# Expert stage written out with If/Else: a front common to all kinds, four high buffers, last down pieces by column halves

### What does this kernel compute?

```python
def _moe_swiglu(h, w_router, w_gate, w_up, w_down):     # h [256,1024], 8 experts, hidden 3584
    top_val, top_idx = lax.top_k(h @ w_router, 2)
    gates = jax.nn.softmax(top_val, axis=-1)
    ...
    sizes = jnp.bincount(flat_e, length=N_EXPERTS)
    padded = (sizes + MOE_BLOCK - 1) // MOE_BLOCK * MOE_BLOCK
    ...
    def expert_block(args):
        xb, e = args
        return (jax.nn.silu(xb @ w_gate[e]) * (xb @ w_up[e])) @ w_down[e]
    ys = lax.map(expert_block, (xs, blk_e)).reshape(cap, d)
    return jnp.zeros_like(h).at[buf_t].add(ys * buf_g[:, None].astype(h.dtype))
```

### What was edited?

- The hardware loops are gone: the eight experts are written out one after the other on each engine, and the three `If`s become `If` / `Else` holding `If` / `Else`.
- Ahead of each branch stands a front common to all kinds. On TensorE it is the first gate pieces on block 0, on ScalarE and VectorE the split of pieces 2 and 3. Block 1 of a two-block expert is gathered behind the branch, and its products with the first four pieces follow those of block 0. The two gathers use other PSUM banks.
- High parts have four buffers, so ScalarE waits for the piece four back, and hidden rows are taken one piece later in its order and VectorE's.
- The last two down pieces are multiplied column half by column half. The copy of the output rows and the scatter start with the first half.
- The high part of the next expert's piece 0 is made before this expert's last transposed rows. The first two high parts of expert 0 and a low part are made among the router's work, and the clearing of the accumulator moves behind the first selection.

```diff
@@ the order of ScalarE and VectorE
-        after.setdefault(min(piece_of("u", c) + 3, PER_EXPERT - 1), []).append(("hidden", c))
-        after.setdefault(min(before + 2, PER_EXPERT - 1), []).append(("transposed", c))
+        after.setdefault(min(piece_of("u", c) + 4, PER_EXPERT - 1), []).append(("hidden", c))
+        after.setdefault(min(before + 3, PER_EXPERT - 1), []).append(("transposed", c))
...
@@ TensorE
+            def expert_front(e):
+
+                pe.wait_ge(sem("x_lo_0"), e + 1)
+                for half in range(2):
+                    wait_low(PER_EXPERT * e + half)
+                    token_rows(e, "g", 0, half, 0, 1, False)
...
                 if blocks == 2:
+
+                    pe.wait_ge(sem("acc_done"), 4 * e + 1)
                     gather(1, rows[1])
+                    for half in range(2):
+                        wait_low(g0 + 2 + half)
+                        token_rows(e, "u", 0, half, 0, blocks, narrow)
                     pe.wait_ge(sem("x_lo_1"), e + 1)
...
+                    if kind == "d" and c == EC - 1:
+                        wait_low(g0 + j + 1)
+                        for half in range(2):
+                            for ft in range(4):
+                                for n in range(blocks):
+                                    ins = hidden_rows(e, c, ft, half, n, narrow)
+                                if half and ft % 2:
+                                    ins.then_inc(sem("piece_used"), 1)
+                            if half == 0:
+                                ins.then_inc(sem("y_half_done"), 1)
...
-                pe.wait_ge(sem("y_copied"), e + 1)
-                for kt in range(KT):
...
+                for j in range(4):
+                    if j % 2 == 0:
+                        pe.wait_ge(sem("y_copied"), 2 * e + j // 2 + 1)
...
-            with pe.Fori(0, E - 1) as e:
-                kind = pe.value_load(FLAGS[0:1, bass.ds(e, 1)], min_val=0, max_val=2)
+            for e in range(E):
+                expert_front(e)
+                kind = pe.value_load(FLAGS[0:1, e:e + 1], min_val=0, max_val=2)
                 with pe.If(kind < 1):
                     expert(e, 1)
-                with pe.If(kind == 1):
-                    expert(e, 2, narrow=True)
-                with pe.If(kind > 1):
-                    expert(e, 2)
...
+                with pe.Else():
+                    with pe.If(kind < 2):
+                        expert(e, 2, narrow=True)
+                    with pe.Else():
+                        expert(e, 2)
+                    pe.nop()
@@ ScalarE (VectorE has the same frame)
+            def expert_front(e):
+
+                nc.scalar.activation(TMP[:, 4:5], SMALL[:, 5:6], ACT.Silu)
+                expert_high(e, 2)
+                expert_high(e, 3)
...
+                for h in range(2):
+                    if h:
+                        act.wait_ge(sem("piece_used"), PER_EXPERT * (e + 1))
+                    else:
+                        act.wait_ge(sem("y_half_done"), e + 1)
+                    for n in range(blocks):
+                        i = nc.scalar.activation(YS[:, D * n + 512 * h:D * n + 512 * h + 512], PS[:, 4 + 2 * n + h, :], ACT.Copy)
+                    i.then_inc(sem("y_copied"), 1)
```

More of the change, by code:

```diff
@@ L42 @@
 SPLITS = 3
+HIGHS = 4
 BANKS = 8
@@ L253, in vector_order @@
         before = piece_of("d", c - 1) + 1 if c else piece_of("g", 1) + 1 if blocks == 1 else piece_of("u", 0) + 1
-        after.setdefault(min(piece_of("u", c) + 3, PER_EXPERT - 1), []).append(("hidden", c))
-        after.setdefault(min(before + 2, PER_EXPERT - 1), []).append(("transposed", c))
+        after.setdefault(min(piece_of("u", c) + 4, PER_EXPERT - 1), []).append(("hidden", c))
+        after.setdefault(min(before + 3, PER_EXPERT - 1), []).append(("transposed", c))
     steps = []
-    for q in range(PER_EXPERT):
+    for q in range(4, PER_EXPERT):
         steps.append(("split", q))
-        if q == piece_of("u", 0) + 3:
+        mine = sorted(after.get(q, []), key=lambda x: (x[0] != "hidden"))
+        if q == PER_EXPERT - 1:
+            steps += [x for x in mine if x[0] == "hidden"] + [("next", 0)]
+            mine = [x for x in mine if x[0] != "hidden"]
+        steps += mine
+        if q == piece_of("u", 0) + 4:
             steps.append(("scatter_matrix", 0))
-        steps += sorted(after.get(q, []), key=lambda x: (x[0] != "hidden"))
     return steps
@@ L308, in build @@
         HTL = over("HTL", 1024, area_end - 4 * (SPLITS * PIECE + KT * 256 + 2048))
+        HI3 = over("W_HI3", PIECE, area_end - 4 * (15360 + SPLITS * PIECE - 8192))
         PS = ctx.enter_context(nc.psum_tensor("PS", [128, BANKS, 512], f32))
@@ L431, in narrow_tokens @@
         def narrow_tokens():
[L433 removed]
+            return PS[:, 6:8, :].rearrange("p a (n s) -> p (a n) s", s=128)[:, :, 0:64]
         def narrow_hidden(b):
@@ L441, in hidden_bank, with scatter_bank, high_part, low_part @@
             return 6 if blocks == 1 else 2
+        def scatter_bank(blocks, j):
+            return ((6, 7, 4, 5) if blocks == 1 else (4, 6, 5, 7))[j]
+        def high_part(g, a, b):
+            k = g % HIGHS
+            return HI3[:, a:b] if k == SPLITS else HI[:, k * PIECE + a:k * PIECE + b]
+        def low_part(g, a, b):
+            at = (n_pre + g) % SLOTS * PIECE
+            return LO[:, at + a:at + b]
         def turn(blocks, c):
@@ L518, in _ @@
             expert_pieces(n_pre, lambda s: wait_written(sp, pieces[n_pre - SLOTS + s][6]))
-            with sp.Fori(1, E * PER_EXPERT // SLOTS) as i:
+            for i in range(1, E * PER_EXPERT // SLOTS):
                 expert_pieces(n_pre + SLOTS * i, lambda s: sp.wait_ge(sem("piece_used"), SLOTS * i + (s - SLOTS + 1)))
@@ L957, in two, with token_rows @@
                 return mm(out, a[0], b[1], False, last)
-            def expert(e, blocks, narrow=False, last=False):
+            def token_rows(e, kind, c, half, n, blocks, narrow):
+                g = PER_EXPERT * e + piece_of(kind, c) + half
+                out = PS[:, 2 * (kind == "u") + n + turn(blocks, c), :]
+                for i in range(4):
+                    kt = 4 * half + i
+                    x = slice(128 * (KT * n + kt), 128 * (KT * n + kt) + 128)
+                    w = (high_part(g, 512 * i, 512 * i + 512), low_part(g, 512 * i, 512 * i + 512))
+                    ins = (two if narrow and n else three)(out, (XH[:, x], XL[:, x]), w, kt == 0, kt == KT - 1)
+                return ins
@@ new lines, in hidden_rows, with wait_low @@
+            def hidden_rows(e, c, ft, half, n, narrow):
+                g = PER_EXPERT * e + piece_of("d", c) + ft // 2
+                w = 1024 * (ft % 2) + 512 * half
+                x = slice(512 * n + 128 * ft, 512 * n + 128 * ft + 128)
+                return (two if narrow and n else three)(
+                    PS[:, 4 + 2 * n + half, :], (HTH[:, x], HTL[:, x]), (high_part(g, w, w + 512), low_part(g, w, w + 512)),
+                    c == 0 and ft == 0, c == EC - 1 and ft == 3)
+            def wait_low(g):
+                pe.wait_ge(sem("lo_made"), g + 1)
@@ new lines, in expert_front, with scatter_matrix @@
+            def expert_front(e):
[3 more added lines that the diff above has]
+                    token_rows(e, "g", 0, half, 0, 1, False)
+            def scatter_matrix(e, blocks):
+                pe.wait_ge(sem("acc_done"), 4 * e + 1)
+                pe.wait_ge(sem("onehots"), e + 1)
+                for n in range(blocks):
+                    for t in range(2):
+                        i = nc.tensor.transpose(PS[:, 7, 256 * n + 128 * t:256 * n + 128 * t + 128],
+                                                PG[:, t, 128 * n:128 * n + 128], IDENT)
+                i.then_inc(sem("gt_written"), 1)
@@ L963, in expert @@
+            def expert(e, blocks, narrow=False):
                 rows = (128, 64 if narrow else 128)
+                last = e == E - 1
+                g0 = PER_EXPERT * e
                 if blocks == 2:
+                    pe.wait_ge(sem("acc_done"), 4 * e + 1)
                     gather(1, rows[1])
+                    for half in range(2):
+                        wait_low(g0 + 2 + half)
+                        token_rows(e, "u", 0, half, 0, blocks, narrow)
                     pe.wait_ge(sem("x_lo_1"), e + 1)
-                pe.wait_ge(sem("x_lo_0"), e + 1)
@@ L969, in expert @@
-                for kind, c, j in expert_order():
-                    if kind == "u" and c and blocks == 2:
+                    for kind in "gu":
+                        for half in range(2):
+                            token_rows(e, kind, 0, half, 1, blocks, narrow).then_inc(sem("piece_used"), 1)
+                else:
+                    nc.tensor.transpose(PS[:, 3, 0:128], IDENT, IDENT).then_inc(sem("gathered_1"), 1)
+                    for half in range(2):
+                        wait_low(g0 + 2 + half)
```

(161 more changed lines are left out.)

32 lines of the change are left out of this document (13 added, 19 removed).

### What does the profiler show before the change?

How to read it: one execution, slowest core, us unless ns; L and a number is a source line. 1 busy time by engine, 2 the same in 40 slices (tenths; PEclk the granted TensorE clock), 3 DMA queues, 4 the chain that set the end, 5 groups by cost and what they waited for, 6 DMA issues and landing times.

```text
span 2584.1 us, 26885 instructions
## 1 busy us (share of the span) xinstructions
PE 2363.0 (91%) x10416; PEld 1748.4 (68%) x10417; DVE 1399.6 (54%) x1295; ACT 1099.1 (43%) x1022; POOL 0.2 (0%) x4
## 2 busy tenths in 40 slices
PE   7998999999999989867897979998979798899996
PEld 2854464378876549535786867887868687688785
DVE  2424753432220062654786855565868687366685
ACT  2324211332220142232675744455757576354573
POOL 0000000000000000000000000000000000000000
PEclk9999989999999999888898989999989899899998
DMA  8130421422212423102596955665969698366593
GB/s 337 45 114 33 163 98 65 163 83 97 88 70 76 158 98 123 74 15 84 191 375 233 375 198 187 223 226 216 377 234 368 237 368 309 122 222 226 214 374 114
DMA packets 67809, 476.15 MB, mean 184 GB/s; under 512 B 7312, under 2 KB 8464, under 8 KB 12048
## 3 DMA queue, kind: packets, MB, share of 16 engines
q1 hardware_dynamic: 66560, 471.33, 48.3%
q10 hardware_dynamic: 1040, 2.10, 0.2%
HBM read 472.35 MB, written 1.05 MB: 183 GB/s over the span
## 4 chain that ended last, share of the span: by engine, by line
PE 46%; issue 3%; DVE 2%; ACT 2%; DVEq 0%; ACTq 0%
PE PS L544 44%; PE PS L941 1%; DVE W_LO L1842 1%; ACT W_HI L1340 0%; ACT L1375 0%; ACT AREA L1394 0%; ACT AREA L1375 0%; DVE X L1499 0%; DVE H L1494 0%; DVE AREA L1876 0%; DVE AREA L1834 0%; DVE AREA L1916 0%; PE PS L1009 0%; ACT AREA L1372 0%; DVE H L1820 0%
## 5 line engine op out<-in xcount | busy, mean ns | idle before, releaser
L1842 DVE TENSOR_TENSOR W_LO<-RAW,W_HI 128x2048 fp32r<-128x2048 f32 x336 | 766.0, 2291 | 226.4 <-ACT W_HI L1340 225.6
L1340 ACT ACTIVATE W_HI<-RAW 128x2048 fp32r<-128x2048 f32 x336 | 641.2, 1915 | 262.2 <-PE PS L544 258.9
L544 PE MATMUL PS<-W_HI,XH 128*128 128x512 f32 x1120 | 451.0, 403 | 54.6 <-issue 46.3
L544 PE MATMUL PS<-W_LO,XH 128*128 128x512 f32 x1120 | 443.9, 396 | 0.0
L544 PE MATMUL PS<-W_HI,XL 128*128 128x512 f32 x896 | 355.1, 396 | 0.0
L544 PE MATMUL PS<-AREA_R 128*128 128x512 f32 (+2 forms) x896 | 320.9, 362 | 8.2 <-DVE H_R L1478 5.2
L544 PEld LDWEIGHTS PS<-W_HI,XH 128*128 128x128 f32 x1120 | 215.1, 192 | 103.0 <-issue 54.4
L544 PE MATMUL PS<-AREA 64*128 64x128 f32 (+6 forms) x1264 | 211.0, 361 | 65.3 <-issue 41.2
L1485 DVE TENSOR_TENSOR W_LO<-RAW,AREA_R 128x2048 fp32r<-128x2048 f32 (+3 forms) x51 | 108.9, 2140 | 266.7 <-ACT AREA_R L1118 266.6
L544 PE MATMUL PS<-H_R,AREA_R 128*128 128x512 f32 (+2 forms) x656 | 252.2, 384 | 0.0
L544 PEld LDWEIGHTS PS<-W_LO,XH 128*128 128x128 f32 x1120 | 215.5, 192 | 43.5
(11 more groups left out here) (198 smaller groups left out, 2180.1 us busy)
## 6 DMA issues: line engine op xcount, KB each, us to landing
RAW<-stream_dram SPq DMA_DIRECT2D x433, 1024.0 KB, 4.9
RAW<-stream_dram SPq DMA_DIRECT2D x16, 704.0 KB, 4.2
X<-x_dram ACTq DMA_DIRECT2D x1, 2048.0 KB, 29.3
CONST<-const_dram SPq DMA_DIRECT2D x1, 1632.0 KB, 12.5
RAW<-stream_dram SPq DMA_DIRECT2D x2, 768.0 KB, 7.9
out_dram<-X SPq DMA_DIRECT2D x1, 1024.0 KB, 4.5
PARAM<-param_dram SPq DMA_DIRECT2D x1, 762.5 KB, 4.3
RAW<-stream_dram SPq DMA_DIRECT2D x1, 512.0 KB, 3.8
```

Of the source, the lines that this page charges most:

```text
L544: return nc.tensor.matmul(out, lhsT, rhs, start=start, stop=stop)
L1340: nc.scalar.activation(HI[:, q % SPLITS * PIECE:(q % SPLITS + 1) * PIECE], slot(n), ACT.Copy).then_inc(sem("hi_made"), 1)
L1842: V_.tensor_tensor(LO[:, l0:l0 + PIECE], slot(n), HI[:, q % SPLITS * PIECE:(q % SPLITS + 1) * PIECE].bitcast(f32), ALU.subtract).then_inc( ...
```

### How fast was the old version?

| | |
|---|---|
| median of three runs | 2585.25 us (2580.66 to 2586.41) |
| span of the profiled execution | 2584.1 us |
| TensorE matmul busy | 2363.0 us (91%) |
| VectorE busy, ScalarE busy | 1399.6 us, 1099.1 us |
| kinds of experts 0 to 7, from the trace | one block, except 2 and 6: narrow second block |
| TensorE idle ahead of the first matmul of experts 1 to 7 | 13.25, 13.35, 5.63, 13.43, 13.30, 13.41, 0.66 us |
| VectorE idle ahead of its first instruction in experts 1, 3, 4, 5, 7 | 7.42, 4.17, 7.62, 7.27, 0.77 us |
| DMA while a one-block expert runs (1320 to 1350 us) | 374 GB/s, busy share 0.98 |
| one matmul of 512 columns in that stretch, start to start | 0.226 us |

### What did the forecast say?

TensorE was taken to bound the expert stage, losing time at expert boundaries. Gaps 51, clock 12, copy by halves 7 and block 1's gather 2 sum to 72 us, hence 2513 us, between 2488 and 2545.

### Did it help?

New time over old: 0.9715, so faster.

The changed kernel takes 2511.93 us (2504.38 to 2519.93, four runs) against 2585.83 us before (four runs): ratio 0.9715, 95% interval 0.9697 to 0.9733, 73.9 us faster. The forecast was 2513 us. The profiled execution has a span of 2510.0 us, 74.1 us shorter than the one before.

A forecast was written before the change was run, and what follows sets the result against it.

The forecast's parts named there:

- The gap grows with the number of branches between two bodies: TensorE between expert bodies: 13.25 us behind a one-block expert, 5.63 us behind a narrow one, 0.66 us behind expert 6.
- 51 us from seven gaps, 73 us falling to 22: TensorE's gaps: 3 us for each of five behind one-block experts and two new entries, 0.7 us for each behind narrow.
- 12 of 20 us back from the clock at the starts: Clock drop after long gaps: 2.5 us in each of four starts, 5 us in two narrow ones; shorter gaps return 12.
- 7 of 10.6 us from the copy by halves: Output-row copy: copying by halves hides TensorE's waits for line 1394, 10.6 us, of which 7 are counted.
- 2 us from gathering block 1 ahead of the up matmuls: Two-block experts: gathering block 1 ahead of the up matmuls hides its split, 2 us.
- The start nets nothing: Kernel start: clearing the accumulator leaves the path, two high parts enter it; net nothing.
- The fourth high buffer gives nothing, as TensorE hardly waits for low parts: High-part buffers: a fourth one gains nothing, since TensorE hardly waits for low parts.
- The rival that each jump in straight code costs the whole 13 us: Far jumps cost 13 us behind five one-block experts and in two narrow entries; gaps 102 us, 2605 us; slower: chance 0.03.

### Why was the prediction right?

The main cause of the measured 73.9 us is that fewer far jumps stand between two expert bodies. With the experts written out and If/Else in place of three Ifs, and nothing else of the change, the kernel took 2519.97 us, which is 66.6 of the 73.9 us.

- **The gap grows with the number of branches between two bodies.** Shown. Behind a one-block expert TensorE idled 13.3 us with two skipped bodies and the loop's jump back, 7.8 to 8.7 us with either one branch taken away (loop gone, or one skip gone), 2.9 to 3.3 us with only one jump left (2.7 to 3.8 us in the changed kernel). Each far jump costs about 4.9 us, and about 1.4 us of the sum seem to be hidden behind the 3.7 us of scatter matmuls ahead of it. Behind a narrow expert, whose scatter takes 7.2 us, two jumps left a gap of 5.6 us and one a gap of about 1 us or less. That queued matmuls hide part of a jump rests on comparing these two kinds; no run changed the amount of queued work. It is the far target that costs: one more skip over a single instruction at each boundary added 0.5 us of idle time on average. Around the gap ahead of expert 1 the profile shows 6, 4, 4 and 2 instruction transfers of 16 KB on one queue for kernels with three, two, two and one far jump there: two for each jump. The profile does not name the engine that this queue serves, but its count follows TensorE's jumps. The Trainium skill, page "Runtime: NRT & Kernel Launch", section "Instruction fetch mechanics", has the same picture: instructions are fetched ahead in sequence, and a taken branch out of the fetched window waits for a fetch. The near and far skips and the transfers measured here agree with it.
- **51 us from seven gaps, 73 us falling to 22.** Right. They came to 21.0 us, a gain of 52.0: 17.0 us behind one-block experts (15 forecast), 2.9 us in the two entries of narrow experts (6 forecast, they were cheaper because the front's matmuls run meanwhile), 1.1 us behind narrow ones (1.4 forecast). The eighth gap, behind expert 7, was left out of the forecast; it went from 4.88 to 3.1 us.
- **12 of 20 us back from the clock at the starts.** The total came out, the place did not, and that is luck. TensorE's busy time for the same matmuls fell by 11.9 us, but between the ends of experts 0 and 6, where the shorter gaps lie, only by 6.35 us (954.32 to 947.97). Of these, 3.0 us came in expert 3, whose gap fell from 5.6 to 0.9 us and whose granted clock rose from 0.97 to 1.00. The two narrow starts, put at 5 us each, gave back 0.1 us together (busy time of experts 2 and 6 440.9 us before, 440.8 after). The other 5.6 us came from the start with expert 0 (146.20 to 142.94) and from expert 7 with the end (130.21 to 127.88), for which the forecast had no such term. A gap of 3.5 us still drops the clock: at the start of expert 1 it was 0.59 from 1380 to 1384 us.
- **7 of 10.6 us from the copy by halves.** Slightly low: the wait went to nothing, and with both halves copied at the end again it came back as 11.4 us, and the stretch from the first router matmul on was 8.3 us longer. The rest of the wait was taken from the next gap: the five behind one-block experts came to 14.2 us there and to 17.0 us in the changed kernel.
- **2 us from gathering block 1 ahead of the up matmuls.** Slightly low: the two waits of 1.5 us for its split are gone, 3.0 us.
- **The start nets nothing.** Missed by about 2 us: expert 0's first matmul came 28.4 us behind the first router matmul before and 26.6 us after; 1.4 us of this is busy time, counted above already. At the end two waits of TensorE became 2.2 us shorter, the eighth gap and one for expert 7's last transposed rows (1.8 to 1.4 us), which the forecast did not name.
- **The fourth high buffer gives nothing, as TensorE hardly waits for low parts.** No run took it alone. But the forecast overlooked what comes with the common front: pieces 0 and 1 are released only with the up pieces, and a wait for a low part grew from 0.49 to 1.45 us in each of six one-block experts, 5.8 us. The wait for the first transposed rows of the two narrow experts grew from 5.3 to 6.4 us each, 2.1 us together.

The step that carries the sum, fewer far jumps and so shorter gaps, was right. That the measured 73.9 us came so near the forecast 72 us is in part luck: the clock at the boundaries gave 5.65 us less than forecast and the new waits took 7.8 us, while the copy, the gather, the start and the end gave more.

The rival that each jump in straight code costs the whole 13 us fell: the largest gap with one jump left was 4.8 us, with the front moved behind the branch. What was argued and not run: the late release as cause of the 1.45 us wait rests on the timeline alone, and of the growth of the wait in narrow experts no run shows the cause.

### What carries over to other kernels?

Where a run-time choice stands between large bodies, count the far jumps that an engine takes from the end of one body to the start of the next, the loop's jump back included; here each was worth about 5 us on TensorE, and If/Else with the loop written out left one of three. A single jump behind 7.2 us of queued matmuls left a gap of about 1 us or less here, so independent matmuls just ahead of a jump are worth trying. Before splitting a long wait by putting work in its middle, look at the clock: ahead of the branch the common front took 11.5 us of idle time away, but only 5 us of time, because at the start of each narrow expert the clock fell twice instead of once.

### What did the runs show of the hardware that was not expected?

- Inside the hardware loop the skip of the one-block body, right behind the jump back, cost nothing: the gap ahead of a narrow expert was 13.35 us against 13.25 ahead of a one-block one (8.33 against 8.31 with If/Else in the loop). In straight code the same skip cost 4.1 to 4.5 us (12.59 against 8.09, and 7.41 against 3.31). The instruction transfers of 16 KB fit: in the loop there were six ahead of either kind, in straight code with three Ifs four ahead of the one-block expert and six ahead of the narrow one. Why the skip in the loop needs none, no run here explains.
- The gains of two edits that each shorten a gap added up in idle time (23.7 and 27.1 us apart, 50.9 together) but not in busy time at the clock granted: between the ends of experts 0 and 6 it changed by 3.5 us less and 1.1 us more apart, and 5.95 us less together. The clock came back mainly where a gap all but vanished: in expert 3, behind a narrow one, the changed kernel's gap of 0.9 us in place of 5.6 gave 3.0 us of busy time back, while the two narrow experts, whose longest gap fell from 13.4 to 3.2 us, gave back 0.1 us.
- The rule of 4.9 us for each far jump is TensorE's. VectorE's idle time ahead of experts 1, 4 and 5 was 7.3 to 7.6 us before and 7.3 to 8.1 us with If/Else in the loop; written out it was 3.2, 0.8 and 3.0 us with two skips and 3.1, 0.6 and 2.9 us with one: for it only the jump back of the loop cost extra, 4 us or more, and a second forward skip next to nothing. This was off TensorE's path and not followed up.
